# Modulation sums beside the RWKV recurrence: from VectorE to TensorE, on four column tiles

### Which function is being tuned?

```python
c_act = jax.nn.silu(c)
mod = (c_act @ w_ada[l] + b_ada[l])[:, None, :]      # w_ada: 2048 x 6144
shift, scale, gate = jnp.split(mod, 3, axis=-1)
...
def step(state, inp):                                # the RWKV recurrence
    r_t, w_t, k_t, v_t, kk_t, b_t = inp
    sa = -jnp.einsum('bhvk,bhk->bhv', state, kk_t)
    state = (state * w_t[:, :, None, :] + sa[..., None] * b_t[:, :, None, :]
             + v_t[..., None] * k_t[:, :, None, :])
    return state, jnp.einsum('bhvk,bhk->bhv', state, r_t)
```

### What was edited?

The sums over the input rows are done on TensorE. A piece is multiplied by a 128 x 32 block (two columns of `csk`, the rest zero); four pieces go to four column tiles of one PSUM bank, and four slots (13, 14, 16 and 17) take four pieces each. ScalarE copies the bank at slot 1 of the next scan, TensorE turns it with `sel` at slot 4 (which also adds the four column tiles), and VectorE adds the bias at slot 6. The ring has 8 pieces in place of 4. The bank `pj[0]` holds the sums, so the outputs of all pairs use `pj[2]`. The 64 column-sum matmuls are gone; the last group's copy, turn and addition stand in the first delta stage.

```diff
 (delta stage, TensorE)
-                if 1 < n:
-                    if n == 2:
-                        pe.wait_ge(S["r_lu"], 256)
-                    for q in range(4 * n - 8, 4 * n - 4):
-                        last = pe.matmul(shares[:, q:q + 1], acc[:, q // 4, q % 4 * P:q % 4 * P + P], ones[:, 0:1], start=True, stop=True)
-            last.then_inc(S["g_sh"], 1)
+                if n == LATE_TURN:
+                    free["late_turn"](pe, 15)
+            pe.wait_ge(S["r_md"], 16)
...
-LATE = 4
-LATER = {0: 1, 2: 1, 3: 1, 4: 2, 5: 1, 6: 1, 8: 1, 9: 1, 13: 2, 14: 2, 15: 1, 16: 1, 17: 1}
+LATE = 8
+LATE_AT, LATE_ROW, LATE_TURN, LATE_ADD = (13, 14, 16, 17), 1, 4, 6
...
+    acc, turned = pj[0], pj[0][:, 0:8].rearrange("p (c s) -> p c s", s=2)
+    def late_row(act, m):
+        act.wait_ge(S["r_lu"], 16 * m + 16)
+        act.activation(modr, acc[:, 0:512], ACT.Copy).then_inc(S["r_lr"], 1)
+    def late_turn(pe, m):
+        pe.wait_ge(S["r_lr"], m + 1)
+        for c in range(4):
+            last = pe.matmul(turned[:, c], modr[:, c * P:c * P + P], sel, start=True, stop=True)
+        last.then_inc(S["r_lt"], 1)
+    def late_add(dve, m):
+        dve.wait_ge(S["r_lt"], m + 1)
...
-    outs = [b[:, 0:LAT].rearrange("p (c t) -> p c t", t=64) for b in (pj[2], pj[0])]
+    O = pj[2][:, 0:LAT].rearrange("p (c t) -> p c t", t=64)
...
-                            if begins and i >= 2:
-                                pe.wait_ge(S["r_y"], i)
+                            if begins and i:
+                                pe.wait_ge(S["r_y"], 1 + i)
...
+            def later(m, n):
+                if m and n == LATE_TURN:
+                    late_turn(pe, m - 1)
+                if n in LATE_AT:
+                    s = LATE_AT.index(n)
+                    if s == 0:
+                        pe.wait_ge(S["r_cs"], 2)
+                        if m:
+                            pe.wait_ge(S["r_md"], m)
+                    for k in range(4):
+                        x = 16 * m + 4 * s + k
+                        pe.wait_ge(S[f"r_lw{x % LATE}"], x // LATE * 16 + 16)
+                        pe.matmul(acc[32 * k:32 * k + 32, 0:512], cs32[:, 4 * s + k], late[:, x % LATE], start=s == 0, stop=s == 3).then_inc(S["r_lu"], 1)
...
 (VectorE, in later(m, n))
-                for k in range(at, at + LATER.get(n, 0)):
-                    c, a = csk[:, 3 * k + which:3 * k + which + 1], acc[:, m]
-                    dve.wait_ge(S[f"r_lw{k % LATE}"], m * (256 // LATE) + k // LATE * 16 + 16)
-                    if k == 0:
-                        dve.tensor_scalar(a, late[:, k % LATE], c, None, ALU.mult).then_inc(S["r_lu"], 1)
-                    else:
-                        dve.wait_ge(S["r_lu"], m * 16 + k)
-                        dve.scalar_tensor_tensor(a, late[:, k % LATE], c, a, ALU.mult, ALU.add).then_inc(S["r_lu"], 1)
+                if m and n == LATE_ADD:
+                    late_add(dve, m - 1)
```

More of the change, by code:

```diff
@@ L648, in delta_core @@
     ss = pjl[:, 0:LAT]
-    gate, mod2, acc = e["gate"], e["mod2"], e["arena"][:, CORE - 16 * 512:].rearrange("p (g c) -> p g c", c=512)
-    shares = pjc[:, 0:64]
     NT, NX = 8, 6
@@ L928, in rest @@
                     heads_out(OUT_ACT.index(n))
+                if n == LATE_ROW:
+                    free["late_row"](act, 15)
                 start(1, n)
@@ L1092, in rest @@
             start(2, 0)
-            dve.wait_ge(S["g_sh"], 1)
-            dve.tensor_tensor(gate[:], shares[:, 0:KT], pr("b_ada", 96).rearrange("p (n s) -> p n s", s=2)[:, 32:48, 0], ALU.add)
-            dve.tensor_tensor(mod2[:], shares[:, KT:64], pr("b_ada2", 48), ALU.add).then_inc(S["g_md"], 1)
+            free["late_add"](dve, 15)
             for m in range(GH):
@@ L1099, in rest @@
                 norm(GH - 1, n)
-            dve.wait_ge(S["g_md"], 1)
+            dve.wait_ge(S["r_md"], 16)
         return start, rest
@@ L2114, in phase_rwkv @@
     SA = [carve(2, 64) for _ in range(2)]
-    late = carve(LATE, 512)
     e["at"][0] = max(e["at"][0], at_out + 6200)
@@ L2131, in phase_rwkv @@
                 then=arena[:, at_set:at_out], last=arena[:, at_out:at_kept])
+    late, modr, cs32 = carve(LATE, 512), carve(512), carve(KT, 32)
+    csk, sel, pr, gate, mod2 = (e[k] for k in ("csk", "sel", "pr", "gate", "mod2"))
+    acc, turned = pj[0], pj[0][:, 0:8].rearrange("p (c s) -> p c s", s=2)
[9 more added lines that the diff above has]
+        dve.wait_ge(S["r_lt"], m + 1)
+        if m < 4:
+            b = pr("b_ada", 96).rearrange("p (n s) -> p n s", s=2)[:, 32 + 4 * m:36 + 4 * m, 0]
+            dve.tensor_tensor(gate[:, 4 * m:4 * m + 4], turned[:, :, 0], b, ALU.add).then_inc(S["r_md"], 1)
+        else:
+            k = slice(4 * m - 16, 4 * m - 12)
+            dve.tensor_tensor(mod2[:, k], turned[:, :, 1], pr("b_ada2", 48)[:, k], ALU.add).then_inc(S["r_md"], 1)
+    free.update(late_row=late_row, late_turn=late_turn, late_add=late_add)
     delta_sync, delta_tensor, delta_scalar, delta_vector = delta_core(nc, e, free)
-    csk, acc = e["csk"], e["arena"][:, CORE - 16 * 512:].rearrange("p (g c) -> p g c", c=512)
-    assert e["at"][0] <= CORE - 16 * 512, e["at"][0]
     group_banks = tp8[:].rearrange("p a b c -> p (a b c)").rearrange("p (s d x) -> p s d x", s=2, d=2)[:, :, :, 0:UN * 64]
@@ L2334, in scan @@
                 m = i * 2 + hh
-                O = outs[i % 2]
                 for j in range(UN):
@@ L2363, in scan @@
                     fill(3 * j)
+                    later(m, 3 * j)
                     pe.wait_ge(S["r_wc"], m * 6 + j + 1)
@@ L2368, in scan @@
                     fill(3 * j + 1)
+                    later(m, 3 * j + 1)
                     pe.wait_ge(S["r_sac"], m * 6 + j + 1)
@@ L2378, in scan @@
                     fill(3 * j + 2)
+                    later(m, 3 * j + 2)
+            def later(m, n):
[11 more added lines that the diff above has]
+                        pe.matmul(acc[32 * k:32 * k + 32, 0:512], cs32[:, 4 * s + k], late[:, x % LATE], start=s == 0, stop=s == 3).then_inc(S["r_lu"], 1)
             def heads_out(i):
@@ L2383, in heads_out @@
                 for c in range(8):
-                    last = [pe.matmul(outs[i % 2][hs, c], Oc[hs, c], istk[hs], start=True, stop=True) for hs in HEADS]
+                    last = [pe.matmul(O[hs, c], Oc[hs, c], istk[hs], start=True, stop=True) for hs in HEADS]
                 done(last, "r_yt")
@@ L2456, in scan @@
                         fill(n)
+                        if m and n == LATE_ROW:
+                            late_row(act, m - 1)
             def heads_out(i, n):
@@ L2507, in link @@
                 dve.wait_ge(S["r_v"], n_[0])
+            dve.memset(cs32[:], 0.0).then_inc(S["r_cs"], 1)
+            dve.wait_ge(S["r_cs"], 1)
+            dve.tensor_copy(cs32[:, :, 0:2], csk.rearrange("p (k s) -> p k s", s=3)[:, :, 0:3:2]).then_inc(S["r_cs"], 1)
             dve.memset(eps[:], 64e-5).then_inc(S["r_v0"], 1)
@@ L2561, in later @@
             def later(m, n):
-                which = 0 if m < 4 else 2
-                at = sum(LATER.get(q, 0) for q in range(n))
-                for k in range(at, at + LATER.get(n, 0)):
-                    c, a = csk[:, 3 * k + which:3 * k + which + 1], acc[:, m]
-                    dve.wait_ge(S[f"r_lw{k % LATE}"], m * (256 // LATE) + k // LATE * 16 + 16)
-                    if k == 0:
-                        dve.tensor_scalar(a, late[:, k % LATE], c, None, ALU.mult).then_inc(S["r_lu"], 1)
-                    else:
-                        dve.wait_ge(S["r_lu"], m * 16 + k)
-                        dve.scalar_tensor_tensor(a, late[:, k % LATE], c, a, ALU.mult, ALU.add).then_inc(S["r_lu"], 1)
+                if m and n == LATE_ADD:
+                    late_add(dve, m - 1)
             def scan(i, hh, fill):
@@ L2592, in heads_out @@
             def heads_out(i, n):
-                O, yT = outs[i % 2], outs[i % 2].rearrange("p c t -> p (c t)")
+                yT = O.rearrange("p c t -> p (c t)")
                 if n == 0:
@@ L3343 @@
 q_conv q_nc q_nl q_ns q_pre q_ps q_rc q_rows q_rw q_sig q_silu q_sq q_ss q_st q_v0 q_vs q_zs q_zz q_tr
-p_bs p_bv p_bz p_cs p_done p_ev p_ex p_hi p_ka p_kr p_lo p_lw p_mix p_mv p_out p_pre p_rk p_rt p_sg p_split p_sq p_ss p_th p_v p_v0 p_vc p_vs p_vt p_vx p_w0 p_w1 p_x p_zs r_b16 r_ds r_la r_lc r_lb r_ls r_lp r_m r_o r_oc r_p r_pa r_pe r_q r_s r_sa r_sac r_sd r_sq r_st r_t r_tr r_tt r_u r_v r_v0 r_vr r_w r_wc r_x r_xs r_y r_yt r_yx r_z r_zero r_zs r_lu r_lw0 r_lw1 r_lw2 r_lw3 r_h1 r_h2 r_h3 r_h4 r_fl r_fb r_zm r_pd
```

(1 more changed line is left out.)

### What did one profiled run look like?

One profiled execution on the slowest core, in us unless ns is written; L12 is line 12 of the kernel. 1 busy time (PEld: TensorE's weight loads), 2 busy tenths in 40 slices (PEclk: granted clock), 3 DMA queues, 4 the chain that ended last, 5 costly groups with the idle time before them and its releaser, 6 DMA issues. The chain is left out here.

```text
span 3390.7 us, 71127 instructions
## 1 busy us (share of the span) xinstructions
PE 2961.2 (87%) x30422; PEld 2485.3 (73%) x30422; DVE 1998.7 (59%) x3450; ACT 1032.4 (30%) x1668; POOL 712.0 (21%) x526
## 2 busy tenths in 40 slices
PE   5999999989999938788878688878979999998896
PEld 2688888868888737777777687766867778785484
DVE  5465465555555426677776557863242999996223
ACT  3345465443333302222222123321023444413102
POOL 0000000000000002222222100007853344473383
PEclk8999999989999969999999679998989999999998
DMA  9424434435545445555565334417332222221331
GB/s 395 170 75 149 132 117 149 134 118 167 180 154 187 126 128 176 174 179 180 178 188 181 105 121 126 131 56 265 95 120 84 81 81 75 81 93 44 130 99 68
DMA packets 265224, 465.80 MB, mean 137 GB/s; under 512 B 108224, under 2 KB 156576, under 8 KB 258544
## 3 DMA queue, kind: packets, MB, share of 16 engines
q1 hardware_dynamic: 213152, 364.71, 33.0%
q0 software_dynamic: 20672, 67.27, 6.2%
q10 hardware_dynamic: 31120, 29.72, 2.8%
HBM read 382.60 MB, written 81.63 MB: 137 GB/s over the span
## 5 line engine op out<-in xcount | busy, mean ns | idle before, releaser
L1152 PE MATMUL pjl<-high,w_high 128*128 128x512 f32 x816 | 324.5, 398 | 29.2 <-DVE low L2792 16.4
L1154 PE MATMUL pjl<-high,w_low 128*128 128x512 f32 x816 | 319.9, 392 | 0.0
L1153 PE MATMUL pjl<-low,w_high 128*128 128x512 f32 x816 | 319.7, 392 | 0.0
L3220 DVE SCALAR_TENSOR_TENSOR arena<-arena,par 128x512 f32<-128x512 f32 x232 | 293.0, 1263 | 6.8
L2188 POOL DMA_DIRECT2D arena_r<-in_w_ada x256 | 137.5, 538 | 570.1 <-DVE arena_r L2572 476.1
L1135 POOL TENSOR_TENSOR w_low<-ring_o,w_high 128x1024 fp32r<-128x1024 f32 x88 | 226.8, 2577 | 6.9
L2862 POOL TENSOR_TENSOR w_low<-ring_o,w_high 128x1024 fp32r<-128x1024 f32 x64 | 169.3, 2646 | 250.1 <-ACT w_high L3049 249.7
L1133 POOL TENSOR_TENSOR w_high<-ring_o,cst 128x1024 fp32r<-128x1024 f32 x88 | 174.0, 1977 | 213.5 <-PE pjl L1154 66.0
L1283 DVE TENSOR_TENSOR wl_in<-ring,wh_in 128x1024 fp32r<-128x1024 f32 x136 | 164.1, 1220 | 86.5 <-ACT wh_in L1276 86.4
L1264 PE MATMUL xu<-h_high,wh_in 128*128 128x512 f32 x512 | 207.9, 406 | 0.0
L1152 PEld LDWEIGHTS pjl<-high,w_high 128*128 128x128 f32 x816 | 154.6, 189 | 72.6 <-issue 27.0
(11 more groups left out here) (508 smaller groups left out, 7015.5 us busy)
## 6 DMA issues: line engine op xcount, KB each, us to landing
ring<-in_w_lr SPq DMA_DIRECT2D x136, 512.0 KB, 4.3
arena_r<-in_w_ada POOLq DMA_DIRECT2D x256, 256.0 KB, 3.8
arena_p<-in_w_ada SPq DMA_DIRECT2D x32, 1024.0 KB, 8.5
ring_o<-in_w_out SPq DMA_DIRECT2D x64, 512.0 KB, 3.7
ring_o<-in_w SPq DMA_DIRECT2D x64, 512.0 KB, 3.7
arena_r<-rk_d SPq DMA_DIRECT2D x47, 384.0 KB, 5.0
rk_d<-arena_p SPq DMA_DIRECT2D x72, 192.0 KB, 1.9
arena_p<-gate_rows SPq DMA_DIRECT2D x32, 386.0 KB, 6.2
```

The source lines that it names most:

```text
L1152: pe.matmul(lat, wh[:, c], ah, start=kk == 0, stop=False)
L1153: pe.matmul(lat, wh[:, c], al, start=False, stop=False)
L1154: last = pe.matmul(lat, wl[:, c], ah, start=False, stop=kk == KT - 1)
L3220: link(dve.scalar_tensor_tensor(ca[:], x[:, o:o + LAT], w[:, o:o + 1], ca[:], ALU.mult, ALU.add))
```

### How fast was the old version?

| | before |
|---|---|
| median of 3 runs | 3385.26 us |
| profiled execution, its time | 3392.42 us |
| its span | 3390.7 us |
| PE busy | 2961.2 us (87%) |
| DVE busy | 1998.7 us (59%) |
| ACT busy | 1032.4 us (30%) |
| POOL busy | 712.0 us (21%) |
| PE, DVE busy in 1560 to 1730 us (170 us of scans) | 137.24, 120.66 us |
| granted TensorE clock there, DMA share | 0.96, 0.59 |

### What happened to the run time?

The edit cost 0.95% of the run time.

The changed kernel takes 3420.68 us (median of 4 runs, 3416.46 to 3421.55), the kernel before 3384.19 us beside it. The ratio is 1.0095, 95% interval 1.006 to 1.0129: slower by 0.6 to 1.3%, 36 us by the medians. The profiled execution after took 3421.55 us with a span of 3419.8 us, 29.1 us more than the span before.

A forecast was written before the change was run, and what follows sets the result against it. It took a chain of short TensorE, ScalarE and VectorE steps as the bound, with the new tail limited by weights. Scans +40 us, 9 us back behind them: net +31, shaded to +28, 3413 us, 8 in 10 between 3365 and 3450.

The forecast's parts named there:

- The forecast of the scans: All 16 scans: growth of 2.5 us per scan from tail and head together, 40 us in all.
- The tail was forecast to grow by 3 us: Slot 13 to the next scan's first state product: limited by weights, from 9.2 to 12.2 us.
- 0.86 us apart: Scan's end: the 8 unbuffered pieces are issued after slot 13's matmuls, at least this far apart.
- a piece land 3.8 us after its issue: Scan's end: the unbuffered weight pieces need 3.8 us to land, part of a 10.8 us sum.
- 12.2 us were forecast: Whole new tail: 10.8 us for the pieces, then the last matmuls and the next scan's product.
- The head was forecast to gain 0.5 us: Earlier part of each scan: loses about 1.5 us of idle time, gains 1 us for the turn.
- The turn was priced rightly: TensorE's turn of the sums, once per scan: about 1 us.
- The idle time was put at 2 to 3 us per head: TensorE earlier in the scan, before the tail: at most 2 to 3 us idle.
- a denser TensorE's clock at 3 us in all: Whole kernel: the granted clock may favour a denser TensorE, so net +31 us was shaded to +28.
- The added matmuls were priced from groups on four column tiles: TensorE, 16 matmuls per scan: eight took 1.92 us in the opening stage, so four slots cost 3.8 us.
- 9 us were forecast back: After the scans: 64 column sums of 26 us fall away, but the gs_d load is waited for.
- The strongest way to the other side: Weights land as asked: tail 7 us, head loses 2 us, 3325 us; any faster outcome had chance 0.25.

### Why was the prediction right, and which terms were not?

**The main cause.** The change makes the kernel 36 us slower because TensorE, which takes its instructions in the order of the program, wants all 16 weight pieces of a scan within four slots at the scan's end, while the ring holds 8. The other 8 are loaded while TensorE stands, and the stretch from there to the next scan (the tail) grew by 5.6 us per scan, more than the rest of the scan (the head) and the stage behind the scans gave back. In the profile of the changed kernel TensorE's weight loads wait 89.2 us for `in_w_ada`. With a ring of 4 the kernel took 3523.51 us in one run, 103 us more. With all matmuls kept and only eight pieces ever loaded it took 3306.47 us in one run, 114 us less, and 94 us of the difference lie in the tails. With 16 pieces and the loads spread over the next scan, the same matmuls and the same bytes took 3369.94 us.

**Direction, size and range.** Forecast was 3413 us in 3365 to 3450, with slower at 0.60; measured 3420.68 us. The forecast of the scans was +40 us; they grew by 40.9 us (647.8 to 688.7). That this met so closely is in part luck, as the next two terms show.

**The tail was forecast to grow by 3 us.** It grew by 5.6 us in the mean (8.4 to 14.0). The mechanism was right, the size was not. The forecast put the issues of the missing eight pieces 0.86 us apart, but that was the pace of VectorE's updates before; with nothing to wait for, GpSimd needs 0.53 us (eight in 4.24 us). It let a piece land 3.8 us after its issue; in bursts of eight the median is 5.7 us. These two cancel in part: from the first issue to the last piece's use were 10.9 us, where the forecast had 9.8 us (7 x 0.86 + 3.8). From slot 13 on, the tail followed in the timeline after took 13.6 us where 12.2 us were forecast. The rest of the miss is that one tail stood for the mean: counted as in the means, the tail that the forecast read before was 9.5 us, and the mean over 15 is 8.4 us.

**The head was forecast to gain 0.5 us** (1.5 us of idle off, 1 us of turn on). It gained 3.1 us (32.5 to 29.4). The turn was priced rightly: 15 of them cover 15.8 us. The idle time was put at 2 to 3 us per head and was 4.4 us; it fell by 2.0 us, to 2.4 us. The larger miss is that TensorE's own work became shorter: its busy time in the 16 heads fell from 449.0 to 432.0 us with the turns in it, so to 416.2 us without them, which is 0.93 of what it was. The granted clock there rose from 0.92 to 0.98, by about the same factor; the forecast had put a denser TensorE's clock at 3 us in all. In 1560 to 1730 us of each kernel, before and after (us, then per engine busy time and records, granted clock, DMA share, GB/s):

```profile
1560.00:1730.00 170.00, 137.24 (x4248) 132.90 (x4244) 120.66 (x341) 35.81 (x78) 36.53 (x68) 0.96 0.59 180
```

```profile
1560.00:1730.00 170.00, 155.52 (x4044) 125.51 (x4048) 72.65 (x257) 35.74 (x77) 31.00 (x59) 1.00 0.54 168
```

Over the whole of the scans it was 0.93 before and 0.98 after, means of stretches at 1.2 and at 2.4 GHz. In the kernel before, TensorE was busy 0.92 of the 3.30 us up to 1588.4 us, at a granted clock of 1.00; in the 1.6 us behind them the clock was 0.51, near the lower level, and eight records took 0.69 us that elsewhere took 0.45. That the shorter idle time raised the clock is argued from this; no run changed the one alone. The two misses, +2.6 us in the tail and -2.6 us in the head, cancel, which is luck: the sum of +2.5 us per scan was met although the tail's term was half of what happened and the head's a sixth.

**The added matmuls were priced from groups on four column tiles in the opening stage, 1.92 us for two groups.** That held: 1.06 us for the eight records of a group. The Trainium skill, TensorEngine Tiling (Array Packing), Key Properties, says that tiles work independently and run their loads and matmuls in parallel; this trace agrees, as eight records of at least 0.59 us each end within 1.06 us, where one matmul of the full width and the same 512 columns, two records, takes 1.13 us in the delta scans at the same granted clock of 1.00. Where the weights are there, the tail with all of these matmuls is 7.7 us, less than the 8.4 us before.

**Behind the scans 9 us were forecast back.** The stretch there is 13.3 us shorter in the traces. With the 64 column sums alone taken out of the kernel before, it was faster by 9 us in the medians (0.9959 to 0.9992), and that stretch was 10.7 us shorter. That only a part of the 26 us comes back, because the load of `gs_d` is waited for, was right: TensorE waits 14.00 us for it after the change, 1.92 us before.

**The strongest way to the other side, 3325 us if the weights land as fast as they are asked for,** names a real gain, 3306.47 us without the loads. But a ring deep enough for it does not bring it: with 16 pieces the kernel took 3452.01 us, since the 4 MB burst then delayed the inverse blocks, which come back from memory at a scan's start in transfers of 24 KB: the longest landed 16.8 us after its issue (10.8 us in the changed kernel, 6.9 us with the loads spread), and VectorE waited 82.8 us for them, 8.5 us of these in the first scan, where every kernel has such a wait. The granted clock fell too, to 0.90 over the scans. Both go with the burst: with 16 pieces and the loads spread over the next scan the clock was 0.99 and the kernel took 3369.94 us (0.9926 to 0.9968 of before). The Trainium skill, DMA: Bandwidth & Descriptors, Issuing engines are not separate DMA queues, says that DMAs of any issuer run on the same 16 DMA engines and interleave. The traces agree: the blocks' return is issued by SyncE and the weights by GpSimd, and the return lands after 2.2 us without the weights and after 5.7 us beside the bursts of the changed kernel (medians).

**Left open.** 63 us lie between the kernel with spread loads and the one with almost none; waits for small transfers are a part of it, their sum was not isolated. What the clock alone gave was not measured either. The outputs' move to one bank was not run alone; in the scans after, the output step that it can make wait (L2378) has one row of idle time, 1.9 us, whose cause no row names.

### What carries over to other kernels?

When a consumer is moved to an in-order engine and its uses are bunched where that engine is idle, count the buffers against the bunch: pieces beyond the ring are waited for where they are used (here 6.2 us per scan for 8 of 16 missing, 12.8 us for 12), and everything behind them on the engine stands too. A deeper ring alone was no cure here, since it turned the refill into one burst of 4 MB; pace the refills by the consumer's own progress, away from small transfers that the critical path waits for. And check a per-iteration sum by its parts over all iterations, since one iteration read from a timeline can be off by a tenth or more (9.5 us against a mean of 8.4 us) in a way that another term hides.

### What did the runs show that was not expected?

- Doubling the ring made the kernel slower, 3420.68 to 3452.01 us, and one more wait on GpSimd made that kernel 82 us faster, with the same bytes.
- GpSimd issues 256 KB pieces 0.53 us apart when nothing holds it. Eight in a row needed 10.9 us from the first issue to the last piece's use, 2.1 MB or about 190 GB/s, beside the small transfers.
- The granted clock over the scans was 0.93 before and 0.98 after, though TensorE had more matmuls after; its idle time in the heads fell from 71.0 to 38.4 us. With a ring of 16 that idle time was 123.0 us and the clock over the scans 0.90.
- Waiting can show as busy time: the 512 records of the new matmuls cover 68.2 us when their pieces are there and 139.9 us when these land one by one.
